# A feed-forward layer on eight cores: gate and up computed transposed, the activation no longer turned

## The chip, the cores and the metric

One Trainium2 chip, all eight cores. Each core runs the same program on its own 256 of 2048 tokens, with its own copy of the weights streamed from memory. Nothing is exchanged between cores. The metric is the time on the device of the slowest core, in microseconds.

## What is computed

One decoder layer in fp32. The mixer (short convolution, sliding-window attention and cross-attention into 256 memory tokens, concatenated and projected) adds to the residual x and gives y. The part that matters here follows it:

```
y   = x + merged @ w_out                        # (2048, 1024)
yn  = y * rsqrt(mean(y*y) + 1e-6) * norm_ffn     # rms_norm
h   = silu(yn @ w_gate) * (yn @ w_up)            # hidden width 2816
out = y + h @ w_down
```

## The kernel before

**Numbers.** fp32 products are made of three passes over operands split in two (`three_passes`, lines 152 to 156): a high part in a rounded type and the remainder, high x high, high x low, low x high. Weights come in *pieces* of 128 x 2048 fp32. SyncE loads piece i into one of four raw buffers, after `low(i - 4)`. ScalarE rounds it (`high(i)`, line 771, into one of three buffers, after TensorE has used piece i - 3), and VectorE makes the remainder (`low(i)`, line 1085). TensorE waits for that remainder (`wait_split`). Every engine works through an order written out by hand; a wait stops all that stands behind it on that engine.

**Tokens.** A core has T = 2 tiles of 128 tokens. y lies with tokens on the partitions (`m.y`). To multiply it with weights its 128 x 128 blocks are turned on TensorE into PSUM (`turn_y`, line 382 is the transpose). VectorE then multiplies by the gain `norm_ffn` into a staging buffer (`gain_turned`, line 1102), ScalarE rounds (`high_turned`, line 786), VectorE subtracts (`low_turned`, line 1109). The factor rstd of a token is applied later, to the products.

**Feed-forward.** The hidden width is cut into 11 pairs of 256 channels. For each pair there are two gate/up pieces (one for each half of the 1024 input channels; pieces 13 and 14 for pair 0, 15 and 16 for pair 1) and one piece of w_down (17 for pair 0). `gate_up(p, t, half)` has 12 matmuls, with the 128 x 128 block of y stationary and 512 columns of weights moving (256 of gate, 256 of up): tokens on the partitions, one PSUM bank for each tile. `silu` (line 934) and `hidden` (line 1264) apply rstd as a factor for each partition. The product has tokens on the partitions too, so `turn_hidden` (line 645) turns it on TensorE, two transposes for each tile. `high_hidden` (line 941) and `low_hidden` (line 1270) split it, and `down(p, t)` multiplies, 12 matmuls of 512 columns for each tile. TensorE's order is gate/up of pair p, then `down(p - 1, t)` and `turn_hidden(p, t)` for t = 0, 1; in pair 1 both `turn_hidden(0, t)` stand between the halves.

**Around the transition.** After attention the order on TensorE is `out_mem(0)` (12 matmuls), `mean_squares("mem1")`, `out_attn(1, 1)` (12), `turn_y(0)`, `out_mem(1)` (12), `gate_up(0, 0, 0)`, `turn_y(1)`, then the rest of pair 0. Each `add` on VectorE (line 1256) takes one product from PSUM, times its rstd, into y. `turn_y(t)` waits for the last adds of its tile. The rstd of a group is made by a chain of VectorE (`group_means`), ScalarE (`roots`, log and exp) and GpSimd (four Newton steps, lines 161 to 164). A similar chain makes y's rstd behind the squares of y (line 791). The convolution's channels are already computed the other way round (`conv_channels`): weights stationary, 256 or 258 tokens moving, and with them x's rstd as a row, made by `rstd_row` (line 504) with matmuls of ones against diagonals.

Of the kernel before, what the change touches and what calls it, by code (L numbers as in the profile page):

```python
# [7 lines left out]
F32 = mybir.dt.float32  # L8
F32R = mybir.dt.float32r
ALU = mybir.AluOpType  # L10
# [127 lines left out]
def bank_uses():  # L138

    order = {b: [] for b in range(8)}  # L140
    order[0] = ["x1a", "a0", "qT0"] + [f"p{j}" for j in range(0, 12, 2)] + ["y0a", "d00"]
# [3 lines left out]
    order[4] = ["x0a", "q2", "mqT"] + [f"s{j}" for j in range(0, 12, 2)] + ["attn10", "mem10"] + [f"gu{p}0" for p in range(1, PAIRS)]  # L145
    order[5] = ["x0b", "rB"] + [f"s{j}" for j in range(1, 12, 2)] + ["attn11", "mem11"] + [f"gu{p}1" for p in range(1, PAIRS)]
    order[6] = ["a1", "h0", "b0", "conv00", "conv01", "attn00", "mem00", "gu00"] + [f"hT{p}0" for p in range(PAIRS)]
    order[7] = ["a2", "kT", "c0", "kmT", "b1", "conv10", "conv11", "attn01", "mem01", "gu01"] + [f"hT{p}1" for p in range(PAIRS)]
# [30 lines left out]
def memory(nc, keep):  # L179
    def sb(name, shape, dt=F32):  # L180
# [36 lines left out]
                [("silu_gate", [P, T, 2 * P], F32), ("hidden", [P, T, 2 * P], F32)],  # L217
                [("conv_c", [P, CC, CTOK], F32), ("conv_u", [P, CC, CTOK], F32), ("conv_sum", [P, CC, TOK], F32),
                 ("conv_out", [P, CC, TOK], F32)])
    m.sg, m.hid, m.cr, m.u, m.cy, m.mixc = (o[n] for n in ("silu_gate", "hidden", "conv_c", "conv_u", "conv_sum", "conv_out"))  # L220
# [8 lines left out]
    m.r2B = sb("rstd_sq_row", [P, CTOK])  # L229

# [14 lines left out]
def build(nc, d, out):  # L245
    with ExitStack() as ctx:
# [27 lines left out]
        s.silu_ready, s.hh_ready, s.y_final, s.stored = sem("silu_ready"), sem("hh_ready"), sem("y_final"), sem("stored")  # L274
# [6 lines left out]
        TURNED = ["x1a", "x2a", "x1b", "x2b"] + [f"{tile}{half}" for tile in ("x0", "m0", "m1", "y0", "y1") for half in "ab"]  # L281
# [18 lines left out]
        ends.update({gu_piece(p, 1): f"gu{p}1" for p in range(PAIRS)})  # L300
# [25 lines left out]
        with nc.Block() as block:  # L326
# [46 lines left out]
            def _(pe):  # L373
# [233 lines left out]
                def out_mem(t):  # L607
# [3 lines left out]
                    for n in range(2):  # L611
                        out_part("mem", t, n, OUT_MEM, (6, 7), n * BANK)

                def turn_y(t):
                    for b in range(2):

                        U[f"mem{t}{b}"].wait_read(pe)
                        use = U[f"y{t}{'ab'[b]}"]
                        use.wait_free(pe)
                        turn(use, 4 * b, m.y[:, t, :])  # L620

                def gate_up(p, t, half):
                    i = gu_piece(p, half)
                    wait_split(pe, i)
# [3 lines left out]
                    if half == 0:  # L628
                        use.wait_free(pe)
                    for c in range(4):  # L630
                        at = slice(c * BANK, (c + 1) * BANK)
# [3 lines left out]
                    if half == 1:  # L635
                        done.then_inc(use.filled, 1)
                    elif t == T - 1:
                        done.then_inc(s.piece_used, 1)

                def turn_hidden(p, t):  # L640
                    U[f"gu{p}{t}"].wait_read(pe)
                    use = U[f"hT{p}{t}"]
                    use.wait_free(pe)
                    for c in range(2):
# [887 lines left out]
```

## Time and profile before

| | us |
|---|---|
| median of three runs | 324.58 (324.18 to 341.37) |
| the profiled execution | 323.54 |
| its span on the slowest core (core 5) | 321.7 |
| span of the other cores | 319.8 to 321.4 |
| granted TensorE clock, mean of a core | 0.988 to 0.995 |

The span is the time from the first to the last instruction on a core, 1.8 us less than the execution's own time. The page and all rows below are of core 5. PE is TensorE's matmuls, PEld its weight loads, DVE VectorE, ACT ScalarE, POOL GpSimd, SP SyncE. Records of matmuls overlap, since they are pipelined, so starts tell the pace and durations do not. In a row of a timeline, `[0.39 <-DVE ...]` is idle time before the instruction and what ended it. From 131.6 to 318.4 us the kernel is in the feed-forward stage proper.

### The profile page before, as it was taken

To read this page: it belongs to the slowest core of one execution; us is meant where nothing else is said; L and a number is where in the kernel's file an instruction comes from. 1 tells how busy PE (TensorE), PEld (TensorE's weight loads), DVE (VectorE), ACT (ScalarE), POOL (GpSimd) and SP (SyncE) were. 2 spreads that over 40 slices of the span, in tenths; PEclk is the share of its full clock that TensorE was granted. 3 is DMA by queue.
4 is the path that set the end of the run, shared out by engine and by line. 5 is a ranking of instruction groups with operands and counts; after the bars stand their busy time and mean duration, and the time that the engine had idled before them with its cause. 6 is when DMAs were issued, how large, how long until landed. Compare 5 with 4: busy or idle time off the path is not lost.

```text
span 321.7 us, 3956 instructions; the slowest of 8 cores (319.8 to 321.7 us)
## 1 busy us (share of the span) xinstructions
PE 305.9 (95%) x1505; PEld 246.6 (77%) x1505; DVE 184.2 (57%) x238; ACT 170.9 (53%) x269; POOL 18.2 (6%) x67
## 2 busy tenths in 40 slices
PE   6799999999678999999999999999999999999996
PEld 5578887898364788788888888888888888888884
DVE  0495894986938638946454544536455364454513
ACT  1388769898298855574425344353352534425310
POOL 1001312011021110000000000000000000000000
PEclk9999999999979999999999999999999999999999
DMA  6999994541130333338645546455463544630003
GB/s 78 334 304 334 336 344 131 201 175 58 72 132 19 125 120 131 132 130 269 249 136 197 195 141 231 152 176 217 141 252 132 209 182 152 238 133 0 2 0 130
DMA packets 8946, 53.82 MB, mean 167 GB/s; under 512 B 1120, under 2 KB 1248, under 8 KB 3040
## 3 DMA queue, kind: packets, MB, share of 16 engines
q1 hardware_dynamic: 8928, 53.58, 48.4%
q8 instruction: 12, 0.20, 0.2%
q14 instruction: 6, 0.05, 0.0%
HBM read 52.52 MB, written 1.05 MB: 167 GB/s over the span
## 4 chain that ended last, share of the span: by engine, by line
PE 76%; DVE 10%; ACT 6%; DMA 3%; issue 2%; SPq 2%; POOL 1%; DVEq 0%; ACTq 0%
PE bank L154 24%; PE bank L156 23%; PE bank L155 23%; DVE weights_low L1085 4%; DMA x_then_y<-in_x 3%; PE bank L382 2%; DVE probs L1175 2%; ACT probs L895 2%; PE bank L645 1%; DVE row_max L1180 1%; ACT weights_high L771 1%; SPq L345 1%; ACT probs_turned L906 1%; ACT probs L887 1%; PE bank L566 1%
## 5 line engine op out<-in xcount | busy, mean ns | idle before, releaser
L1085 DVE TENSOR_TENSOR weights_low<-weights_raw,weights_high 128x2048 fp32r<-128x2048 f32 x44 | 100.9, 2294 | 66.3 <-ACT weights_high L771 66.3
L771 ACT ACTIVATE weights_high<-weights_raw 128x2048 fp32r<-128x2048 f32 x44 | 84.0, 1911 | 31.7 <-PE bank L156 31.7
L154 PE MATMUL bank<-weights_high,y_high 128*128 128x512 f32 x176 | 70.5, 401 | 0.0
L156 PE MATMUL bank<-weights_high,y_low 128*128 128x512 f32 x176 | 69.5, 395 | 0.0
L155 PE MATMUL bank<-weights_low,y_high 128*128 128x512 f32 x176 | 69.5, 395 | 0.0
L156 PEld LDWEIGHTS bank<-weights_high,y_low 128*128 128x128 f32 x176 | 33.0, 187 | 8.1
L154 PEld LDWEIGHTS bank<-weights_high,y_high 128*128 128x128 f32 x176 | 33.0, 188 | 7.8 <-issue 0.3
L155 PEld LDWEIGHTS bank<-weights_low,y_high 128*128 128x128 f32 x176 | 33.0, 188 | 7.5
L154 PE MATMUL bank<-weights_high,hid_high 128*128 128x512 f32 x88 | 35.7, 406 | 0.0
L155 PE MATMUL bank<-weights_low,hid_high 128*128 128x512 f32 x88 | 34.7, 395 | 0.0
L156 PE MATMUL bank<-weights_high,hid_low 128*128 128x512 f32 x88 | 34.7, 395 | 0.0
L941 ACT ACTIVATE hid_high<-bank 128x256 fp32r<-128x256 f32 x22 | 8.4, 386 | 38.0 <-PE bank L645 38.0
L934 ACT ACTIVATE silu_gate<-bank,rstd_y 128x256 f32<-128x256 f32 x22 | 10.4, 475 | 31.2 <-PE bank L156 31.2
L1264 DVE SCALAR_TENSOR_TENSOR hidden<-bank,rstd_y,silu_gate 128x256 f32<-128x256 f32 x22 | 10.6, 481 | 17.4 <-ACT silu_gate L934 17.4
L1270 DVE TENSOR_TENSOR hid_low<-bank,hid_high 128x256 fp32r<-128x256 f32 x22 | 9.2, 422 | 18.8 <-ACT hid_high L941 18.7
L156 PEld LDWEIGHTS bank<-weights_high,hid_low 128*128 128x128 f32 x88 | 16.5, 187 | 4.0
L155 PEld LDWEIGHTS bank<-weights_low,hid_high 128*128 128x128 f32 x88 | 16.6, 188 | 3.5
L154 PEld LDWEIGHTS bank<-weights_high,hid_high 128*128 128x128 f32 x88 | 16.5, 188 | 3.5
L154 PE MATMUL bank<-weights_high,mix_high 128*128 128x512 f32 x32 | 13.9, 436 | 2.9 <-DVE mix_low L1245 2.9
L154 PE MATMUL bank<-weights_high,x_high 128*128 128x512 f32 (+1 forms) x40 | 15.9, 398 | 0.3 <-DVE x_low L1109 0.3
L156 PE MATMUL bank<-weights_high,x_low 128*128 128x512 f32 (+1 forms) x40 | 15.3, 383 | 0.0
L155 PE MATMUL bank<-weights_low,x_high 128*128 128x512 f32 (+1 forms) x40 | 15.3, 383 | 0.0
(199 smaller groups left out, 418.3 us busy)
## 6 DMA issues: line engine op xcount, KB each, us to landing
weights_raw<-in_pieces SPq DMA_DIRECT2D x45, 1024.0 KB, 5.3
mask<-in_masks SPq DMA_DIRECT2D x1, 1536.0 KB, 17.8
weights_raw<-in_pieces SPq DMA_DIRECT2D x4, 256.0 KB, 7.6
mem_rows<-in_mem SPq DMA_DIRECT2D x2, 512.0 KB, 16.3
out<-x_then_y SPq DMA_DIRECT2D x4, 256.0 KB, 2.1
x_then_y<-in_x SPq DMA_DIRECT2D x2, 256.0 KB, 6.1
x_then_y<-in_x SPq DMA_DIRECT2D x1, 512.0 KB, 8.8
halo_rows<-in_x SPq DMA_DIRECT2D x1, 512.0 KB, 12.0
```

The costliest lines, as they stand in the source:

```text
L154: pe.matmul(out, sh, mh, start=start, stop=False)
L155: pe.matmul(out, sh, ml, start=False, stop=False)
L156: return pe.matmul(out, sl, mh, start=False, stop=stop)
L382: last = pe.transpose(use[:, c * P:(c + 1) * P], of[:, (at + c) * P:(at + c + 1) * P], m.ident[:, :])
L771: act.activation(weights(m.wh, i), m.raw[:, i % RAW_SLOTS, :], ACT.Copy).then_inc(s.high_ready, 1)
L895: last = act.activation(m.pr[:, h + n, 0:KEYS], m.pr[:, h + n, 0:KEYS], ACT.Copy, scale=m.rr[:, h + n:h + n + 1])
L934: act.activation(m.sg[:, t, :], use[:, 0:2 * P], ACT.Silu, scale=m.r["y"][:, t:t + 1]).then_inc(s.silu_ready, 1)
L941: act.activation(m.hh[:, p % 2, :, own(t)], use[:, 0:2 * P].rearrange("p (c q) -> p c q", c=2), ACT.Copy).then_inc(s.hh_ready, 1)
L1085: dve.tensor_tensor(weights(m.wl, i), m.raw[:, i % RAW_SLOTS, :], weights(m.wh, i), ALU.subtract).then_inc(s.low_ready, 1)
L1175: last = dve.scalar_tensor_tensor(out=m.pr[:, h + n, 0:KEYS].rearrange("p (b k) -> p b k", b=2), in0=use[:, n * KEYS:(n + 1) * KEYS].rearr ...
L1264: dve.scalar_tensor_tensor(out=m.hid[:, t, :], in0=use[:, 2 * P:BANK], scalar=m.r["y"][:, t:t + 1], in1=m.sg[:, t, :], op0=ALU.mult, op1=A ...
L1270: dve.tensor_tensor(m.hl[:, p % 2, :, own(t)], use[:, 0:2 * P].rearrange("p (c q) -> p c q", c=2), m.hh[:, p % 2, :, own(t)], ALU.subtract ...
```

## The change

Gate and up are computed transposed: the 128 x 128 block of weights is stationary and all 256 tokens of y move, so hidden channels lie on the partitions. Each 512-column matmul becomes two of 256. A bank holds gate (`G`) or up (`U`) of a pair, for both tiles. The activation no longer needs turning: `turn_hidden` goes. rstd now varies along the columns, so a row of it is needed on all partitions: `y_diagonals` on VectorE, `y_rstd_row` on TensorE (in pair 1, behind the first 12 matmuls of gate), `take_y_row` on ScalarE. VectorE multiplies gate by the row (`scale_gate`), ScalarE applies Silu in SBUF, VectorE multiplies up by the row and then by Silu's result (`hidden`), ScalarE rounds, VectorE subtracts. Each works on 128 x 512 elements once a pair, where before each worked on 128 x 256 twice.

y is split straight from PSUM: ScalarE makes the high part with the gain as its factor in four copies of 128 x 128 (`high_y`), VectorE the remainder in four (`low_y`); the staging step goes. The order around the transition changes on TensorE, ScalarE and VectorE, and piece 15's high part now stands behind the roots of y.

```diff
-                def gate_up(p, t, half):
+                def gate_up(p, half, which, k):
                     i = gu_piece(p, half)
...
-                    use = U[f"gu{p}{t}"]
-                    if p == 0:
-                        pe.wait_ge(s.turned_low, turned(f"y{t}{'ab'[half]}"))
...
                     for c in range(4):
...
-                        done = three_passes(pe, use[:, :], m.yh[:, 4 * half + c, own(t)], m.yl[:, 4 * half + c, own(t)],
-                                            weights(m.wh, i)[:, at], weights(m.wl, i)[:, at],
-                                            half == 0 and c == 0, half == 1 and c == 3)
+                        if p == 0 and which == "G" and k == 0:
+                            pe.wait_ge(s.yl_ready, 4 * SPLIT_Y.index("y1" + "ab"[half]) + c + 1)
+                        at = c * BANK + 2 * P * "GU".index(which) + k * P
+                        done = three_passes(pe, use[:, k * TOK:(k + 1) * TOK], weights(m.wh, i)[:, at:at + P], weights(m.wl, i)[:, at:at + P],
+                                            m.yh[:, 4 * half + c, :], m.yl[:, 4 * half + c, :],
+                                            half == 0 and k == 0 and c == 0, half == 1 and k == 1 and c == 3)
...
-                def turn_hidden(p, t):
...
-                        last = pe.transpose(use[:, c * P:(c + 1) * P], m.hid[:, t, c * P:(c + 1) * P], m.ident[:, :])
+                def y_rstd_row():
+
+                    pe.wait_ge(s.ydiag_ready, 1)
+                    use = U["ry"]
+                    for t in range(T):
+                        last = pe.matmul(use[:, own(t)], m.ones[:, :], m.ydiag[:, t, :], start=True, stop=True)
...
-                    U[f"hT{p}{t}"].wait_read(pe)
+                    pe.wait_ge(s.hl_ready, p + 1)
...
-                out_mem(0)
+                out_mem(0, 0)
+                out_mem(0, 1)
                 mean_squares("mem1", (6, 7), MEAN_C, (1,))
+                out_mem(1, 0)
                 out_attn(1, 1)
-                turn_y(0)
-                out_mem(1)
-                gate_up(0, 0, 0)
-                turn_y(1)
-                gate_up(0, 0, 1)
-                gate_up(0, 1, 0)
-                gate_up(0, 1, 1)
+                turn_y(0, 0)
+                turn_y(1, 0)
+                out_mem(1, 1)
+                turn_y(0, 1)
+                gate_up(0, 0, "G", 0)
+                gate_up(0, 0, "G", 1)
+                turn_y(1, 1)
+                gate_up(0, 0, "U", 0)
+                gate_up(0, 0, "U", 1)
...
                 for p in range(1, PAIRS):
                     for half in range(2):
-                        for t in range(T):
-                            gate_up(p, t, half)
-                        if p == 1 and half == 0:
-                            for t in range(T):
-                                turn_hidden(0, t)
+                        for which in "GU":
+                            for k in range(2):
+                                if (p, half, which, k) == (1, 0, "G", 1):
+                                    y_rstd_row()
+                                gate_up(p, half, which, k)
                     for t in range(T):
                         down(p - 1, t)
-                        turn_hidden(p, t)
```

ScalarE, functions and order:

```diff
+                def high_y(name):
...
+                    for k in range(4):
+                        last = act.activation(m.yh[:, 4 * b + k, own(t)], use[:, k * P:(k + 1) * P], ACT.Copy,
+                                              scale=gain(G_FFN, 4 * b + k))
...
+                def silu(p):
+                    U[f"G{p}"].wait_read(act)
+                    act.activation(m.sg[:, :, :], m.sg[:, :, :], ACT.Silu).then_inc(s.silu_ready, 1)
...
                 high(14)
-                high_turned(m.yh, "y0a", own(0))
-                high_turned(m.yh, "y0b", own(0))
-                high(15)
-                high_turned(m.yh, "y1a", own(1))
-                high_turned(m.yh, "y1b", own(1))
+                high_y("y0a")
+                high_y("y1a")
+                high_y("y0b")
+                high_y("y1b")
...
                 roots("y")
-                silu(0, 0)
+                high(15)
                 high(16)
-                silu(0, 1)
-                high(17)
-                for t in range(T):
-                    high_hidden(0, t)
-                high(18)
+                take_y_row()
+                silu(0)
+                high_hidden(0)
                 for p in range(1, PAIRS):
 
-                    for i in ([] if p == 1 else [3 * p + 14, 3 * p + 15]):
+                    for i in range(3 * p + 14, 3 * p + 16):
                         if i < PIECES:
                             high(i)
-                    for t in range(T):
-                        silu(p, t)
+                    silu(p)
                     if 3 * p + 16 < PIECES:
                         high(3 * p + 16)
-                    for t in range(T):
-                        high_hidden(p, t)
+                    high_hidden(p)
```

VectorE:

```diff
+                def scale_gate(p):
...
+                    dve.tensor_tensor(m.sg[:, :, :], by_token(use[:, :]), row(), ALU.mult).then_inc(use.emptied, 1)
+
+                def hidden(p):
...
+                    dve.tensor_tensor(m.us[:, :, :], by_token(use[:, :]), row(), ALU.mult).then_inc(use.emptied, 1)
...
+                    dve.tensor_tensor(m.hid[:, :, :], m.us[:, :, :], m.sg[:, :, :], ALU.mult).then_inc(s.hid_ready, 1)
...
                 low(13)
                 group_means("mem1")
+                add("mem", 1, 0, "attn")
                 add("attn", 1, 1, "conv")
-                split_turned(m.yl, m.yh, "y0", own(0), G_FFN)
+                low_y("y0a")
+                low_y("y1a")
+                add("mem", 1, 1, "attn")
                 low(14)
-                add("mem", 1, 0, "attn")
-                add("mem", 1, 1, "attn")
-                split_turned(m.yl, m.yh, "y1", own(1), G_FFN)
-                low(15)
+                low_y("y0b")
+                low_y("y1b")
                 dve.wait_ge(s.squared, SQUARES.index("y") + 1)
                 mean("y", D)
-                dve.wait_ge(s.newton_done, root("y"))
-                hidden(0, 0)
+                low(15)
+                y_diagonals()
                 low(16)
-                hidden(0, 1)
-                low(17)
-                for t in range(T):
-                    low_hidden(0, t)
-                low(18)
+                scale_gate(0)
+                hidden(0)
+                low_hidden(0)
                 for p in range(1, PAIRS):
-                    for i in ([] if p == 1 else [3 * p + 14, 3 * p + 15]):
-                        if i < PIECES:
-                            low(i)
-                    for t in range(T):
-                        hidden(p, t)
+                    if 3 * p + 14 < PIECES:
+                        low(3 * p + 14)
+                    scale_gate(p)
+                    if 3 * p + 15 < PIECES:
+                        low(3 * p + 15)
+                    hidden(p)
                     if 3 * p + 16 < PIECES:
                         low(3 * p + 16)
-                    for t in range(T):
-                        low_hidden(p, t)
+                    low_hidden(p)
```

## Rows read from the trace of the kernel before

**Rows 1.** The page, part 1: busy us of each engine, share, instructions.
```profile
PE 305.9 (95%) x1505; PEld 246.6 (77%) x1505; DVE 184.2 (57%) x238; ACT 170.9 (53%) x269; POOL 18.2 (6%) x67
```

**Rows 2.** Waits of TensorE: line, waited for, us in total, times, longest.
```profile
PE bank L154 <- DVE mix_low L1245: 2.9, 1, 2.9
...
PE bank L382 <- DVE x_then_y L1256: 0.4, 1, 0.4
```

**Rows 3.** Windows: us, busy of PE, PEld, DVE, ACT, POOL, clock, DMA share, GB/s.
```profile
59.00:65.00 6.00, 6.00 (x51) 5.96 (x50) 5.83 (x13) 5.91 (x13) 0.00 (x0) 1.00 0.45 168
...
90.00:94.00 4.00, 3.50 (x11) 2.98 (x12) 2.08 (x8) 4.00 (x12) 0.90 (x1) 0.60 0.50 209
...
157.70:174.92 17.22, 17.22 (x79) 13.84 (x78) 8.52 (x7) 7.25 (x7) 0.00 (x0) 1.00 0.52 184
```

**Rows 4.** Timeline of TensorE, 58 matmuls of 512 columns, first and last: start, us.
```profile
132.19 0.39 PE L156 MATMUL bank<-weights_high,y_low 128*128 128x512 f32 x1
...
145.49 0.39 PE L156 MATMUL bank<-weights_high,y_low 128*128 128x512 f32 x1
```

**Rows 5.** Timeline of TensorE, 23 matmuls of 256 columns, first and last.
```profile
75.46 0.28 PE L155 MATMUL bank<-x_low,weights_high 128*128 128x256 f32 x1
...
78.07 0.27 PE L156 MATMUL bank<-x_high,weights_low 128*128 128x256 f32 x1
```

**Rows 6.** Timeline of TensorE, first matmuls of pairs 2 and 3.
```profile
157.70 0.48 PE L154 MATMUL bank<-weights_high,y_high 128*128 128x512 f32 x1
...
174.92 0.48 PE L154 MATMUL bank<-weights_high,y_high 128*128 128x512 f32 x1
```

**Rows 7.** Timeline of TensorE, x's row of rstd (an fp32 matmul is recorded twice).
```profile
43.29 0.69 PE L504 MATMUL bank<-rstd_diagonals,ones 128*128 128x128 f32 x4
```

**Rows 8.** Timeline of TensorE from turn_y(0) to turn_hidden(0).
```profile
123.45 1.03 PE L382 MATMUL bank<-ident,x_then_y 128*128 128x128 f32 x8
124.24 0.48 PE L154 MATMUL bank<-weights_high,mix_high 128*128 128x512 f32 x1
...
129.78 0.40 PE L156 MATMUL bank<-weights_high,y_low 128*128 128x512 f32 x1
130.57 1.31 PE L382 MATMUL bank<-ident,x_then_y 128*128 128x128 f32 x8 [0.39 <-DVE x_then_y L1256]
131.64 0.48 PE L154 MATMUL bank<-weights_high,y_high 128*128 128x512 f32 x1
...
145.72 0.60 PE L645 MATMUL bank<-ident,hidden 128*128 128x128 f32 x4
```

**Rows 9.** Groups of VectorE by line and shape: count, busy us, mean ns, idle before.
```profile
L1085 DVE TENSOR_TENSOR weights_low<-weights_raw,weights_high 128x2048 fp32r<-128x2048 f32 x44 | 100.9, 2294 | 66.3 <-ACT weights_high L771 66.3
L1264 DVE SCALAR_TENSOR_TENSOR hidden<-bank,rstd_y,silu_gate 128x256 f32<-128x256 f32 x22 | 10.6, 481 | 17.4 <-ACT silu_gate L934 17.4
...
L1090 DVE TENSOR_TENSOR weights_low<-weights_raw,weights_high 128x512 fp32r<-128x512 f32 x8 | 5.3, 690 | 2.6 <-ACT weights_high L780 2.5
...
L1238 DVE SCALAR_TENSOR_TENSOR mix_low<-bank,cols,mix_high 128x128 fp32r<-128x128 f32 x12 | 3.4, 342 | 1.1 <-ACT mix_high L916 1.1
...
L1256 DVE SCALAR_TENSOR_TENSOR x_then_y<-bank,rstd_mem,x_then_y 128x512 f32<-128x512 f32 x4 | 2.9, 747 | 0.8 <-PE bank L156 0.6
```

**Rows 10.** Groups of ScalarE by line and shape.
```profile
L791 ACT ACTIVATE probs<-x_then_y 128x1024 f32<-128x1024 f32 x4 | 4.2, 1051 | 0.0
...
L916 ACT ACTIVATE mix_high<-bank,cols 128x128 fp32r<-128x128 f32 x12 | 3.6, 387 | 0.0
...
L786 ACT ACTIVATE y_high<-mem_kv 128x512 fp32r<-128x512 f32 x4 | 2.4, 624 | 2.7 <-DVE mem_kv L1102 2.7
```

**Rows 11.** Timelines of GpSimd and ScalarE in the transition.
```profile
124.88 0.19 POOL L164 TENSOR_TENSOR rstd_mem<-rstd_mem,log_mem 128x1 f32<-128x1 f32 x1
...
123.90 1.90 ACT L771 ACTIVATE weights_high<-weights_raw 128x2048 fp32r<-128x2048 f32 x1
...
137.92 1.28 ACT L934 ACT_TABLE_LOAD   x1 [1.16 <-POOL rstd_y L164]
```

More of the change, by code:

```diff
@@ L140, in bank_uses @@
     order = {b: [] for b in range(8)}
-    order[0] = ["x1a", "a0", "qT0"] + [f"p{j}" for j in range(0, 12, 2)] + ["y0a", "d00"]
+    order[0] = ["x1a", "a0", "qT0"] + [f"p{j}" for j in range(0, 12, 2)] + ["y0a", "ry", "d00"]
     order[1] = ["x1b", "q1", "qT1"] + [f"p{j}" for j in range(1, 12, 2)] + ["y0b", "d01"]
@@ L144, in bank_uses @@
     order[3] = ["x2b", "m0b", "m1b", "kv1", "c1", "stat_conv", "stat_attn0", "stat_attn1", "stat_mem0", "stat_mem1", "y1b", "d11"]
[L145 to L148, printed above, removed]
+    order[4] = ["x0a", "q2", "mqT"] + [f"s{j}" for j in range(0, 12, 2)] + ["attn10", "mem10"] + [f"G{p}" for p in range(1, PAIRS, 2)]
+    order[5] = ["x0b", "rB"] + [f"s{j}" for j in range(1, 12, 2)] + ["attn11", "mem11"] + [f"U{p}" for p in range(1, PAIRS, 2)]
+    order[6] = ["a1", "h0", "b0", "conv00", "conv01", "attn00", "mem00"] + [f"G{p}" for p in range(0, PAIRS, 2)]
+    order[7] = ["a2", "kT", "c0", "kmT", "b1", "conv10", "conv11", "attn01", "mem01"] + [f"U{p}" for p in range(0, PAIRS, 2)]
     return order
@@ L279, in build @@
         SQUARES = ["x", "k", "q", "xm", "km", "y"]
-        TURNED = ["x1a", "x2a", "x1b", "x2b"] + [f"{tile}{half}" for tile in ("x0", "m0", "m1", "y0", "y1") for half in "ab"]
+        TURNED = ["x1a", "x2a", "x1b", "x2b"] + [f"{tile}{half}" for tile in ("x0", "m0", "m1") for half in "ab"]
+        SPLIT_Y = ["y0a", "y1a", "y0b", "y1b"]
         MIX = ["conv", "attn0", "attn1", "mem0", "mem1"]
@@ L610, in out_mem @@
                     U[f"mpv{t}"].wait_read(pe)
[L611 to L620, printed above, removed]
-                def gate_up(p, t, half):
-                    i = gu_piece(p, half)
-                    wait_split(pe, i)
-                    use = U[f"gu{p}{t}"]
-                    if p == 0:
-                        pe.wait_ge(s.turned_low, turned(f"y{t}{'ab'[half]}"))
-                    if half == 0:
+                    out_part("mem", t, n, OUT_MEM, (6, 7), n * BANK)
@@ L629, in gate_up, with turn_y @@
+                def turn_y(t, b):
+                    U[f"mem{t}{b}"].wait_read(pe)
+                    use = U[f"y{t}{'ab'[b]}"]
+                    use.wait_free(pe)
+                    turn(use, 4 * b, m.y[:, t, :])
+                def gate_up(p, half, which, k):
+                    i = gu_piece(p, half)
+                    use = U[f"{which}{p}"]
+                    if which == "G" and k == 0:
+                        wait_split(pe, i)
+                    if half == 0 and k == 0:
                         use.wait_free(pe)
@@ L1267, in low_hidden, with low_y @@
-                def low_hidden(p, t):
-                    use = U[f"hT{p}{t}"]
-                    dve.wait_ge(s.hh_ready, T * p + t + 1)
-                    dve.tensor_tensor(m.hl[:, p % 2, :, own(t)], use[:, 0:2 * P].rearrange("p (c q) -> p c q", c=2),
-                                      m.hh[:, p % 2, :, own(t)], ALU.subtract).then_inc(use.emptied, 1)
+                def low_y(name):
+                    use, b, t = U[name], "ab".index(name[-1]), int(name[1])
+                    dve.wait_ge(s.yh_ready, SPLIT_Y.index(name) + 1)
+                    for k in range(4):
+                        dve.scalar_tensor_tensor(out=m.yl[:, 4 * b + k, own(t)], in0=use[:, k * P:(k + 1) * P],
+                                                 scalar=gain(G_FFN, 4 * b + k), in1=m.yh[:, 4 * b + k, own(t)],
+                                                 op0=ALU.mult, op1=ALU.subtract).then_inc(s.yl_ready, 1)
@@ new lines, in y_diagonals, with by_token, row @@
+                def y_diagonals():
+                    dve.wait_ge(s.newton_done, root("y"))
+                    for t in range(T):
+                        last = dve.tensor_scalar(m.ydiag[:, t, :], m.ident[:, :], m.r["y"][:, t:t + 1], None, ALU.mult)
+                    last.then_inc(s.ydiag_ready, 1)
+                def by_token(a):
+                    return a.rearrange("p (c q) -> p c q", c=2)
+                def row():
+                    return m.yB.unsqueeze(1).to_broadcast([P, 2, TOK])
```

70 lines of the change are left out of this document (39 added, 31 removed).

## The prediction

> **What bounds the kernel now.** I read the page's first part, the waits of TensorE, its windows and then its timeline, because a mean busy share of 95% can hide stretches with other limits. TensorE is busy 305.9 us, 95% of the span of 321.7 [rows 1]. The list of its waits names only 0.4 us in the stretch that the change touches; the large waits lie before 91 us, where nothing is changed [rows 2]. In the windows of the feed-forward stage TensorE has no gap, at clock 1.00, while VectorE works 8.52 and ScalarE 7.25 us of 17.22 [rows 3]. So from about 131 us on the time is a count of TensorE's instructions times their pitch, and VectorE and ScalarE only have to keep their due times.
>
> **The pitch of the matmuls.** Durations overlap, so I take starts. From 132.19 to 145.49 lie 57 steps with 512 moving columns: 13.30 / 57 = 0.2333 us each [rows 4]. The new form, weights stationary and 256 columns of activation moving, is what the convolution's B projection does already: from 75.46 to 78.07 lie 22 steps, 0.1186 us each [rows 5]. Two of them replace one of 512 columns: 0.2373 against 0.2333. Gate and up have 176 x 3 = 528 matmuls of 512 columns, which become 1056: 528 x 0.0040 = **+2.1 us**. The bounds: starts are read to 0.01 us, over 22 steps 0.0005 each, so 0.5 us on 1056; and 0 if the excess is not there in long stretches. So 0 to 2.6; I take 2.1, since the row is of the exact form.
> The Trainium skill speaks against the change here: by "TensorE: Matmul & The Clock Gate", section "Back-to-back issue gap", a matmul's spacing in a stream with weight loads is set by both, about 81 ns at 128 columns and 131 ns at 512. An estimate on that line gives 98 ns at 256, so 65 ns more for each one split, and +34 us in all. By that rule the trace does not agree: the rows give 4 ns. I keep the rows.
>
> **The transposes of the activation.** They leave TensorE: 44, two for each pair and tile. From 157.70 to 174.92 a pair takes 17.22 us, of which 72 x 0.2333 = 16.80 are matmuls, so its four transposes cost 0.42 [rows 6]. Eleven pairs: **-4.6 us**.
>
> **The row of y's rstd** is new on TensorE: two fp32 matmuls in pair 1. The same form at 43.29 is busy 0.69 us, with an end that overlaps what comes next [rows 7]: **+0.5 us** (0.3 to 0.7).
>
> **The transition (120 to 141 us)** is reordered; here the terms can go either way. Before, out_mem(1) is whole and two stretches of stall follow: gate_up(0, 0, 0) ends at 129.78 + 0.23 = 130.01, the next matmul starts at 131.64, and the eight transposes between cost 0.79 by those of 123.45 to 124.24: 0.84 us lost. Pair 1 begins at 145.72 - 24 x 0.2333 = 140.12 [rows 8]. After, step by step from the rows [rows 8 to 11]:
> - TensorE: turn_y began at 123.45; out_mem(1, 0), six matmuls, now stands ahead of it, so turn_y(0, 0) runs from 124.85 to 125.25. turn_y(1, 0) needs the add of mem10, which needs mem1's rstd from GpSimd at 124.88 + 0.19 = 125.07 [rows 11] (its chain starts behind piece 13's remainder, as before). VectorE's add (L1256, 0.75) runs 125.15 to 125.9, so TensorE stalls 0.7 us. The add of attn11 follows to 126.55, and out_mem(1, 1) writes the bank that it empties: 0.15 us more, and it runs 126.6 to 128.0; turn_y(0, 1) to 128.5.
> - ScalarE: piece 14 from 123.90 to 125.8, then per half of a y tile four copies out of PSUM with a gain, an estimate of 1.1 us, four of L916's 0.387 that overlap by 0.1: y0a to 127.0, y1a to 128.1. VectorE's four subtractions, L1238's 0.342 overlapping by as much, are 1.1: y0a to 128.1, y1a's first at 128.5 and then one each 0.26. gate_up waits by chunk, and a chunk lasts 3 x 0.119 = 0.36, so it runs from 128.55 without a stall behind that.
> - VectorE goes on with mem11's add (to 129.9, needed by turn_y(1, 1) at 131.5), piece 14's remainder (to 132.05) and the b halves (turn_y(1, 1) ends at 132.05, y1b's copies on ScalarE at 133.25, its first subtraction at 133.65); half 1 of pair 0 is due at 134.9. Nothing stalls. Pair 0 has 96 matmuls of 0.1186 and ends at 140.6.
> - Piece 15 is now behind the roots of y: the squares follow y1b's copies, 133.2 to 135.5 (two of L791's 1.05 with their reads), mean and roots to 136.2, high(15) to 138.0, its remainder to 140.3, due at 140.6: only 0.3 us of cover. Each us that this chain is later than 140.6 stalls the whole of TensorE, since everything behind it is queued there.
> So pair 1 starts at 140.6 instead of 140.12, 0.5 later, of which 0.2 is pair 0's part of the 2.1 above: **+0.3 us**. Bounds: -0.8, if all stalls go, and +2, if the piece's chain or the a halves come 1.7 later than worked out.
>
> **Behind the row.** VectorE's order is diagonals, piece 16's remainder, scale_gate(0). The remainder ends at 143.0; the row is filled at 142.7 and copied by 143.1 (256 columns, under the 0.63 that L786 takes for 512). It then goes on one path: scale_gate 0.69 (143.85), the table load 1.28 and Silu 0.63 (145.8), hidden 0.69 (146.55), high 0.63, low 0.69 (147.95); piece 17's high follows high_hidden on ScalarE (149.0) and its low 2.29 ends at 151.35 [rows 9 to 11]; 128x512 operations are priced by L1090 on VectorE and L786 on ScalarE. down(0) is due at 140.6 + 11.4 + 0.5 = 152.5: cover 1.15 us, so the cost is nothing. What is queued behind on VectorE is piece 18 (to 154.3), due at 152.5 + 24 x 0.2333 = 158.1. If the cover is gone, each us late at down(0) is one us, paid once.
>
> **Steady pairs.** VectorE has four 128x512 operations of 0.69 instead of two of 0.48 and two smaller ones: some 1 us more, so 9.5 of 17.0 a pair [rows 3, 9]; ScalarE has two of 0.63 instead of four smaller ones. The staging buffers are single, but each is used once a pair. The nearest due time is the next pair's first piece: its remainder now stands behind scale_gate(p), which waits for G, full 24 x 0.1186 = 2.85 us before the pair's end; low then ends about 0.1 us after that end and is due 5.6 us later. hidden(p) and low_hidden(p) are due a whole pair later, at the last pair 5.6 us later where they need 2.8. All covered. SP's loads wait on low(i-4): pieces 18 and 19 start 2 and 4 us later, piece 19 at 140.3; a piece is 1.05 MB, 5.7 us at the window's 184 GB/s [rows 3], and high(19) cannot start before 152.5. Covered.
>
> **Sum.** -4.6 + 2.1 + 0.5 + 0.3 = **-1.7 us**. Span 321.7 becomes 320.0, and the profiled execution's 323.54 becomes 321.8. The shown runs of before have a median of 324.58, 1.0 above their profiled one, which would make it 322.9. I forecast 322.6, nearer to the median.
>
> **Rivals.**
> 1. The gain is lost in the transition. For: two due times with 0.3 and 1.15 us of cover, and a wait on GpSimd put ahead of the transposes. A gap of 2.9 us ahead of 90.50 was followed by a clock of 0.60 over 4 us [rows 2, 3]. With 2 us late and 1.5 us of slow clock: 322.6 + 3.5 = 326.1. Against: each worked wait is under 1 us. Chance 0.12.
> 2. The weight loads become the limit, the other side. In the 256-column windows the loader is busy 5.96 of 6.00 us against 13.84 of 17.22 with 512 columns [rows 3]. If the pitch rises in stretches of 11 us, a pair's worth, where the trace has 6 us at most, each ns on 1056 matmuls is 1.06 us. It is slower by 2% (6.5 us) from 8.2 / 1056 = 8 ns on, a pitch of 0.1264; at 0.130 the time is 322.6 + 12 = 334.6. Against: no part of [rows 5]'s stretch lags, and the clock is 1.00 in the like one from 59 to 65 us [rows 3]. Chance 0.04.
> The Trainium skill's rule on the spacing (TensorE page, section as above) is this rival at its extreme, the +34 us worked out there.
> 3. All stalls of the transition go and the short matmuls cost nothing more: -4.6 + 0.5 - 0.8 = -4.9, so 319.4. For: only the order was worked out. Against: mem1's rstd at 125.07 is fixed. Chance 0.06.
> 4. The change does not do what it says, that is, the transposes were hidden in the matmuls: +2.1 + 0.5 + 0.3 = 2.9, 327.2. Against: the starts in [rows 6]. Chance 0.02.
> Forecast 0.76.
>
> **How the numbers follow.** The likeliest case spans its terms' bounds, 321.0 to 324.5; taking in the nearer half of rivals 1 and 3 gives 320.8 to 325.2. About 2% is what a measurement of this kernel tells from no change. Only rival 2 is slower by that, and a worse form of rival 1: 0.05; faster needs -6.5, more than all gains together: 0.02; within 0.93.
>
> **What the changed profile would show.** Right: no L645; 1056 matmuls of 256 columns with a pitch of 0.1186; a pair of 17.0 us; a stall near 0.7 us ahead of turn_y(1, 0) and next to none at pair 1 and down(0). Wrong: a wait of TensorE on weights_low at pair 1's or down(0)'s start, a wait on y_low ahead of gate_up, or a pitch above 0.12. A clock below 1.00 in the pairs would overturn all of it.

## The result, and the profile after

Over 20 runs each the changed kernel takes 323.16 us (median) against 324.88. Four of the runs before are of a slower state of the chip (340 to 354 us), and the ratio leaves them out: it is 0.9957, 95% interval 0.9941 to 0.9973, so the changed kernel is 1.4 us faster (0.9 to 1.9). Forecast were 1.7 us less and 322.6 us. The gain is clear of noise and far inside 2%.

The span of the profiled execution went the other way, 321.7 to 322.6 us. That is a matter of the start, not of the change: the slowest core is now core 6, and it reaches mem1's squares (the matmuls of `mean_squares("mem1")`) at 122.38 us, where core 5 was at 120.21 before. Core 6 before had been there at 118.47. Among the eight cores that point lies between 118.11 and 120.21 us before and between 118.38 and 122.38 after. On core 6 after, the first long waits of TensorE are for loads of x (2.9 and 2.4 us, ahead of 8.70 and 15.58); how much of the spread they make was not worked out. From that point on the cores agree: to the last matmul it is 197.96 to 197.98 us on all eight before, and 196.67 to 196.70 after. So every comparison of traces below counts from the start of mem1's squares, on the slowest core: to the last matmul it was 318.18 - 120.21 = 197.97 us before and is 319.08 - 122.38 = 196.70 after, 1.27 less, which agrees with the timed runs. In the runs below too the eight cores agree, within 0.15 us, in all but one, a_squares_twice.

The page of after, part 1, answers [rows 1]; VectorE is busier as forecast:

```profile
PE 305.3 (95%) x1993; PEld 271.0 (84%) x1993; DVE 193.8 (60%) x248; ACT 169.6 (53%) x260; POOL 18.2 (6%) x67
```

The groups of TensorE by line and shape: name and shapes, count, busy us, mean ns, idle before. The 1056 matmuls of 256 columns are there, L645's transposes of the activation are not.

```profile
L154 PE MATMUL bank<-y_high,weights_high 128*128 128x256 f32 x352 | 99.2, 282 | 0.9 <-DVE y_low L1277 0.9
L156 PE MATMUL bank<-y_high,weights_low 128*128 128x256 f32 x352 | 98.9, 281 | 0.0
L155 PE MATMUL bank<-y_low,weights_high 128*128 128x256 f32 x352 | 98.9, 281 | 0.0
```

The one idle time in these groups is new: 0.9 us, ended by y_low. The window of pair 2, which answers the last of [rows 3] (busy of PE, PEld, DVE, ACT, POOL; clock, DMA share, GB/s):

```profile
161.08:178.03 16.95, 16.95 (x121) 15.86 (x120) 9.40 (x7) 6.90 (x5) 0.00 (x0) 1.00 0.57 197
```

A pair takes 16.95 to 16.97 us in turn (16.96 in the mean) instead of 17.22, without a gap, at clock 1.00. VectorE has 9.40 us of work (forecast 9.5).

The timeline of TensorE through the transition, which answers [rows 8]:

```profile
122.38 0.50 PE L585 MATMUL bank<-cols,mix_sq 128*128 128x1 f32 x4
...
127.02 0.60 PE L387 MATMUL bank<-ident,x_then_y 128*128 128x128 f32 x4
128.08 0.66 PE L387 MATMUL bank<-ident,x_then_y 128*128 128x128 f32 x4 [0.46 <-DVE x_then_y L1270]
128.83 0.47 PE L154 MATMUL bank<-weights_high,mix_high 128*128 128x512 f32 x1
...
130.29 0.60 PE L387 MATMUL bank<-ident,x_then_y 128*128 128x128 f32 x4
131.78 0.36 PE L154 MATMUL bank<-y_high,weights_high 128*128 128x256 f32 x1 [0.89 <-DVE y_low L1277]
...
134.70 0.60 PE L387 MATMUL bank<-ident,x_then_y 128*128 128x128 f32 x4
135.06 0.36 PE L154 MATMUL bank<-y_high,weights_high 128*128 128x256 f32 x1
...
143.65 0.30 PE L154 MATMUL bank<-y_high,weights_high 128*128 128x256 f32 x1
...
145.09 0.61 PE L650 MATMUL bank<-rstd_diagonals,ones 128*128 128x128 f32 x4
145.45 0.36 PE L154 MATMUL bank<-y_high,weights_high 128*128 128x256 f32 x1
```

Four transposes without a wait take 0.36 us to the start of the matmul behind them (134.70 to 135.06), and 0.43 where four more follow (0.79 for eight in [rows 8]). So turn_y(1, 0) starts 0.63 us late (128.08 against 127.45), out_mem(1, 1) 0.39 late (128.83 against 128.44), and gate_up(0, 0, "G", 0) 1.13 late (131.78 against 130.65): 2.15 us of stalls, against 0.84 before, so 1.3 more. (The idle times in brackets are shorter, since a matmul's recorded duration reaches beyond the start of the next.) Pair 1 starts at 143.65, 21.27 us behind mem1's squares; before it was 140.12 - 120.21 = 19.91. That is 1.36 us later, of which 0.16 is pair 0's share of the slower pitch: the transition costs +1.2 us. That is the 1.3 of stalls, less 0.1 in the steps where one kind of matmul follows another.

The first of these waits is the forecast one: VectorE's add of mem10 waits for GpSimd.

```profile
127.27 0.75 DVE L1270 SCALAR_TENSOR_TENSOR x_then_y<-bank,rstd_mem,x_then_y 128x512 f32<-128x512 f32 x1 [1.58 <-POOL rstd_mem L164]
```

What made the last wait so long is in the timeline of ScalarE. Before, piece 14's high part ran at once behind the roots of mem1 ([rows 11], 123.90, 3.69 us behind the squares). After, it waits:

```profile
127.28 1.91 ACT L784 ACTIVATE weights_high<-weights_raw 128x2048 fp32r<-128x2048 f32 x1 [1.11 <-PE bank L156]
129.09 3.19 ACT L943 ACTIVATE y_high<-bank,cols 128x128 fp32r<-128x128 f32 x12
```

It starts 4.90 us behind the squares, 1.21 later, and the releaser is a matmul. `high(14)` overwrites the buffer of piece 11 = 14 - 3, and piece 11 is used up by out_attn(1, 1). With out_mem(1, 0) put ahead of it that ends six matmuls, 1.4 us, later. The four copies of y0a and then of y1a are queued behind `high(14)`, VectorE's subtractions behind those, and gate_up behind them.

The account from mem1's squares on:

| term | forecast | measured | where |
|---|---|---|---|
| transposes of the activation | -4.6 | -4.7 | below; doubling them cost 4.85 |
| pitch of 256 columns | +2.1 | +1.8 | 16.96 - 16.80 = 0.16 a pair, 11 pairs |
| row of y's rstd | +0.5 | +0.44 | 0.36 to the next start, and 0.08 behind it |
| transition | +0.3 | +1.2 | as above |
| sum | -1.7 | -1.3 | trace; -1.4 timed |

The first line is what the others leave: from pair 1's start to the last matmul it was 178.06 us before and is 175.43 after, 2.63 less, though ten pairs at the new pitch (+1.6) and the row (+0.44) stand in it.

### The profile page after: what moved, and what is told of

Read it like the earlier page. It is cut to its first block, busy times and chain, and to the rows that moved or that the text cites. A ratio compares the mean times of both kernels' runs of the same rounds, so it can differ in the third digit from the quotient of the medians.

```text
span 322.6 us, 4880 instructions; the slowest of 8 cores (318.7 to 322.6 us)
## 1 busy us (share of the span) xinstructions
PE 305.3 (95%) x1993; PEld 271.0 (84%) x1993; DVE 193.8 (60%) x248; ACT 169.6 (53%) x260; POOL 18.2 (6%) x67
## 4 chain that ended last, share of the span: by engine, by line
PE 80%; DVE 8%; ACT 4%; DMA 3%; issue 1%; SPq 1%; POOL 1%; DVEq 0%; ACTq 0%
PE bank L154 25%; PE bank L155 25%; PE bank L156 25%; DMA x_then_y<-in_x 3%; DVE weights_low L1099 2%; PE bank L387 2%; DVE probs L1189 2%; DVE row_max L1194 1%; ACT weights_high L784 1%; ACT probs L908 1%; PE bank L571 1%; PE bank L544 1%; PE bank L558 1%; ACT probs L897 1%; DVE conv_sum L1232 1%
## 5 line engine op out<-in xcount | busy, mean ns | idle before, releaser
L154 PE MATMUL bank<-y_high,weights_high 128*128 128x256 f32 x352 | 99.2, 282 | 0.9 <-DVE y_low L1277 0.9
L156 PE MATMUL bank<-y_high,weights_low 128*128 128x256 f32 x352 | 98.9, 281 | 0.0
L155 PE MATMUL bank<-y_low,weights_high 128*128 128x256 f32 x352 | 98.9, 281 | 0.0
L154 PEld LDWEIGHTS bank<-y_high,weights_high 128*128 128x128 f32 x352 | 66.3, 188 | 1.5 <-issue 1.1
L155 PEld LDWEIGHTS bank<-y_low,weights_high 128*128 128x128 f32 x352 | 66.3, 188 | 0.4
L156 PEld LDWEIGHTS bank<-y_high,weights_low 128*128 128x128 f32 x352 | 66.3, 188 | 0.0
L1300 DVE TENSOR_TENSOR silu_gate<-bank,rstd_row 128x512 f32<-128x512 f32 x11 | 7.6, 691 | 38.0 <-PE bank L156 38.0
L954 ACT ACTIVATE silu_gate<-silu_gate 128x512 f32<-128x512 f32 x11 | 7.0, 633 | 15.5 <-DVE silu_gate L1300 15.5
L154 PE MATMUL bank<-x_high,weights_high 128*128 128x258 f32 (+1 forms) x48 | 13.9, 289 | 0.1
L156 PE MATMUL bank<-x_high,weights_low 128*128 128x258 f32 (+1 forms) x48 | 13.5, 282 | 0.0
```

The lines of the kernel that those rows point to most:

```text
L154: pe.matmul(out, sh, mh, start=start, stop=False)
L155: pe.matmul(out, sh, ml, start=False, stop=False)
L156: return pe.matmul(out, sl, mh, start=False, stop=stop)
L954: act.activation(m.sg[:, :, :], m.sg[:, :, :], ACT.Silu).then_inc(s.silu_ready, 1)
L1300: dve.tensor_tensor(m.sg[:, :, :], by_token(use[:, :]), row(), ALU.mult).then_inc(use.emptied, 1)
```

## The experiments

All ratios are against the kernel before.

**1. The transposes doubled, in the kernel before.**

```diff
-                    for c in range(2):
+                    for c in (0, 1, 0, 1):
                         last = pe.transpose(use[:, c * P:(c + 1) * P], m.hid[:, t, c * P:(c + 1) * P], m.ident[:, :])
```

> The kernel before, with each of the 44 transposes of the activation done twice; the output is unchanged. Theory (each transpose stands in TensorE's stream at its full 0.105 us, as a pair's 17.22 us against 72 pitches shows): a pair takes 17.64 us and the kernel 4.6 us more, about +1.4%. Rival (part of what a pair takes beyond its matmuls is a wait or the switch between kinds of matmul, which doubling does not double): +2 to +3 us.

Measured: 1.0157 (1.0126 to 1.0187), +5.1 us (4.1 to 6.1). From mem1's squares (121.95) to the last matmul (324.77) it is 202.82 us, 4.85 more than before. TensorE's timeline, a whole pair from its first matmul to the next pair's:

```profile
160.32 0.48 PE L154 MATMUL bank<-weights_high,y_high 128*128 128x512 f32 x1
...
174.40 0.60 PE L645 MATMUL bank<-ident,hidden 128*128 128x128 f32 x4
...
177.99 0.48 PE L154 MATMUL bank<-weights_high,y_high 128*128 128x512 f32 x1
```

17.67 us against 17.22 in [rows 6]: the four extra transposes cost 0.45, the four that were there 0.42. None of it is hidden, and the rival falls: rival 4 of the prediction with it.

**2. The matmuls split in two, in the kernel before.**

```diff
-                        at = slice(c * BANK, (c + 1) * BANK)
-                        done = three_passes(pe, use[:, :], m.yh[...], m.yl[...], weights(m.wh, i)[:, at], weights(m.wl, i)[:, at], ...)
+                        for k in range(2):
+                            at = slice(c * BANK + k * 2 * P, c * BANK + (k + 1) * 2 * P)
+                            done = three_passes(pe, use[:, k * 2 * P:(k + 1) * 2 * P], m.yh[...], m.yl[...], weights(m.wh, i)[:, at], weights(m.wl, i)[:, at], ...)
```

> The kernel before, with each gate/up matmul of 512 columns made as two of 256 with the same stationary block loaded twice: 528 matmuls become 1056, nothing else changes. Theory: two steps of 0.1186 us for one of 0.2333, +2.1 us, about +0.6%. Rival (a matmul pays for its weight load beyond the columns, as the Trainium skill's line of spacings over columns has it): +34 us. Rival (no excess in long stretches): 0.

Measured: 1.0001 (0.9982 to 1.0019), 0 us (-0.6 to +0.6); from the squares (120.60) to the end (318.84) 198.24 us, 0.27 more. A pair:

```profile
158.24 0.37 PE L154 MATMUL bank<-weights_high,y_high 128*128 128x256 f32 x1
...
175.48 0.37 PE L154 MATMUL bank<-weights_high,y_high 128*128 128x256 f32 x1
```

17.24 us, 0.02 more than with 512 columns. My own expectation of +2.1 falls too: twice as many matmuls and weight loads cost next to nothing by themselves. The estimate of +34 us, on a line through the spacings of 81 ns at 128 columns and 131 ns at 512 that the Trainium skill gives ("TensorE: Matmul & The Clock Gate", section "Back-to-back issue gap"), does not agree with this run, which measures none.

So the 0.16 us a pair that the changed kernel pays comes with something else that the change does: the blocks of weights stand and the activation moves.

**3. The order of the three passes, in the changed kernel.**

```diff
     pe.matmul(out, sh, mh, start=start, stop=False)
-    pe.matmul(out, sh, ml, start=False, stop=False)
-    return pe.matmul(out, sl, mh, start=False, stop=stop)
+    pe.matmul(out, sl, mh, start=False, stop=False)
+    return pe.matmul(out, sh, ml, start=False, stop=stop)
```

> The changed kernel with the three passes in another order: high x high, low x high, high x low in the order of stationary operands high, low, high, so that no two matmuls in a row load the same block (now the second pass loads the first's again). In the changed kernel a pair takes 16.96 us, 0.16 more than 72 pitches of 512 columns; the split alone, in b_split_512, gave 0.02. Theory A (the excess comes with the moved operand's role, whatever the order): 16.96 a pair stays, within 0.03. Theory B (it comes with loading the same block twice in a row): the pair falls to about 16.84. The order of the sums changes the last bits of the result only.

One execution of 323.00 us. From the first matmul of pair 2 to that of pair 3:

```profile
159.56 0.28 PE L154 MATMUL bank<-y_high,weights_high 128*128 128x256 f32 x1
...
176.51 0.28 PE L154 MATMUL bank<-y_high,weights_high 128*128 128x256 f32 x1
```

16.95 us, as in the changed kernel. So it is not that a block is loaded twice in a row. What in the exchange of the operands makes the step 0.1183 us, where half of 0.2333 would be 0.1167, stays open.

**4. out_attn(1, 1) first again, in the changed kernel.**

```diff
-                out_mem(1, 0)
                 out_attn(1, 1)
+                out_mem(1, 0)
```

> The changed kernel, with out_attn(1, 1) again ahead of out_mem(1, 0) on TensorE; nothing else moves. Theory (the stall of 0.89 us ahead of gate_up comes from piece 14's high part, which waits until out_attn(1, 1) has used piece 11, and that now ends six matmuls = 1.4 us later): high(14) starts about 1.1 us earlier, the stall at gate_up falls to under 0.1 us, the time by 1.0 us against the changed kernel. Rival (the four small copies and four small subtractions per half are what is late): the stall stays above 0.6 us and the time falls by less than 0.3.

Timed: 0.9954 (0.9929 to 0.9978), which cannot tell a gain of 1 us from none. The trace can: `high(14)` starts at 126.87, 3.70 us behind the squares (123.17), as in the kernel before, and gate_up follows the transposes at once:

```profile
128.92 0.66 PE L387 MATMUL bank<-ident,x_then_y 128*128 128x128 f32 x4 [0.51 <-DVE x_then_y L1270]
...
131.14 0.60 PE L387 MATMUL bank<-ident,x_then_y 128*128 128x128 f32 x4
131.50 0.37 PE L154 MATMUL bank<-y_high,weights_high 128*128 128x256 f32 x1
```

From the squares to gate_up 8.33 us instead of 9.40, and to the last matmul 195.63 instead of 196.70: 1.07 less, on the expectation. The eight small copies and subtractions are as many as before and hold nothing up.

**5. The same wait taken off the path in another way.**

```diff
-                high(14)
                 high_y("y0a")
                 high_y("y1a")
+                high(14)
                 high_y("y0b")
```

> The changed kernel, with ScalarE's high(14) behind y0a's and y1a's high parts instead of ahead of them; TensorE and VectorE keep their order. The same wait is taken off the path in another way than in a_attn_first: out_attn(1, 1) still ends 1.4 us later, but nothing of y's a halves is queued behind high(14). Theory: the 0.89 us stall ahead of gate_up is gone, from mem1's squares to pair 1 20.2 us instead of 21.27, and nothing new waits on piece 14. Rival (the small copies and subtractions themselves are late): the stall stays above 0.5 us.

Measured: 0.9927 (0.9900 to 0.9953), 2.4 us under the kernel before. TensorE's timeline:

```profile
129.34 0.60 PE L387 MATMUL bank<-ident,x_then_y 128*128 128x128 f32 x4
129.69 0.37 PE L154 MATMUL bank<-y_high,weights_high 128*128 128x256 f32 x1
```

The stall ahead of gate_up is gone; gate_up comes 8.27 us behind the squares (121.42), the last matmul 195.56, 1.14 less than in the changed kernel. Two edits that share only the release of `high(14)`'s queue give the same 1.1 us. So the release of piece 11's buffer is shown as the cause of the missed part of the transition.

**6. The cover at pair 1.** Here cover is the time from the end of a piece's remainder to the start of the matmul that needs it. First the chain to piece 15's remainder was made 2.3 us longer:

```diff
+                steps.then_wait(square_y(0))
+                steps.then_wait(square_y(1))
                 steps.then_wait(square_y(0))
                 square_y(1).then_inc(s.squared, 1)
```

> The changed kernel with the squares of y computed twice on ScalarE, the same result. It delays the chain to piece 15's remainder by the 2.3 us of a second set. Theory (that chain has 0.15 us of cover at pair 1 and each us beyond stalls all of TensorE): a wait of TensorE on weights_low of 2.1 us at pair 1's start, pair 1 at 23.4 us behind mem1's squares instead of 21.27, and +2.1 us in the time. Rival (piece 15 has slack that the profile does not show, or the stall is won back in pair 1): pair 1 starts at most 1 us later and the time is within 0.5.

Measured: 1.0106 (1.0075 to 1.0138), against 0.9957 for the changed kernel: +1.5%, some 4.8 us and more than twice the expected 2.1. TensorE's timeline at pair 1 on the slowest core (core 5), and the windows around it:

```profile
146.03 0.38 PE L154 MATMUL bank<-y_high,weights_high 128*128 128x256 f32 x1 [2.11 <-DVE weights_low L1101]
146.25 0.34 PE L155 MATMUL bank<-y_low,weights_high 128*128 128x256 f32 x1
146.39 0.41 PE L156 MATMUL bank<-y_high,weights_low 128*128 128x256 f32 x1
146.60 0.41 PE L154 MATMUL bank<-y_high,weights_high 128*128 128x256 f32 x1
...
148.52 1.06 PE L650 MATMUL bank<-rstd_diagonals,ones 128*128 128x128 f32 x4
149.23 0.56 PE L154 MATMUL bank<-y_high,weights_high 128*128 128x256 f32 x1
```

```profile
140.00:144.00 4.00, 3.92 (x34) 3.71 (x32) 0.49 (x2) 3.72 (x6) 0.78 (x4) 1.00 0.00 0
...
146.00:150.00 4.00, 3.98 (x20) 3.98 (x21) 2.56 (x3) 0.39 (x1) 0.00 (x0) 0.57 0.58 217
```

The wait is the expected one, on weights_low: pair 1 starts 2.29 us later than in the changed kernel (23.56 behind the squares against 21.27). But behind it the granted clock is 0.57, mostly its lower level of 1.2 GHz, and the steps are 0.213 us instead of 0.118. From the squares (122.47) to the end (323.06) it is 200.59 us, 3.89 more than in the changed kernel.

The other cores show that the slow clock does not have to follow. All eight have the same stall (2.10 to 2.13 us of idle time). On cores 5, 6 and 7 the clock falls behind it, to 0.55 to 0.63 over 3 us, and they take 200.59 to 200.64 us. On cores 0 to 4 it stays at 1.00, and they take 199.04 to 199.07. Core 1:

```profile
142.07 0.39 PE L154 MATMUL bank<-y_high,weights_high 128*128 128x256 f32 x1 [2.11 <-DVE weights_low L1101]
```

```profile
142.00:145.00 3.00, 2.93 (x25) 2.94 (x26) 2.96 (x5) 0.75 (x2) 0.00 (x0) 1.00 0.65 188
```

So the late piece costs 2.4 us on every core, near the expected 2.1, and the slow clock another 1.5 on three of the eight. The time is that of the slowest core, so it can pay both, and how many cores lose the clock in the three further timed runs is not known. The expectation had the mechanism and missed the second price. Why three cores lose the clock and five do not stays open.

Then the opposite, piece 15 brought forward:

```diff
                 high_y("y0b")
+                high(15)
                 high_y("y1b")
...
                 roots("y")
-                high(15)
...
+                low(15)
                 dve.wait_ge(s.squared, SQUARES.index("y") + 1)
                 mean("y", D)
-                low(15)
```

> The changed kernel with high(15) in ScalarE's gap between y0b and y1b and low(15) ahead of y's mean on VectorE; nothing else. Theory (low(15) ends just ahead of its due time, so it costs nothing as it stands): pair 1 starts as in the changed kernel, 21.27 us behind mem1's squares, and the time is the same within 0.2 us; low(15) then ends some 3.5 us ahead of its due time. Rival (pair 1's start is held by low(15)): 0.3 us or more earlier.

One execution of 323.27 us. From the squares (121.00) to the last matmul (317.67) it is 196.67 us, against 196.70: nothing, as expected. VectorE has piece 15's remainder done at 138.46, behind a start of 136.18; pair 1 starts at 142.28, 12 matmuls ahead of the row at 143.70. Cover went from 0.15 to 3.8 us.

**7. The transition put right.** First try:

```diff
-                out_mem(1, 0)
                 out_attn(1, 1)
+                out_mem(1, 0)
...
-                low(13)
                 group_means("mem1")
-                add("mem", 1, 0, "attn")
+                low(13)
                 add("attn", 1, 1, "conv")
+                add("mem", 1, 0, "attn")
```

and piece 15 as in a_15_early.

> The changed kernel with out_attn(1, 1) ahead of out_mem(1, 0) on TensorE, mem1's mean ahead of piece 13's remainder and attn11's add ahead of mem10's on VectorE, and piece 15's high part in ScalarE's gap between y0b and y1b with its remainder ahead of y's mean. Theory (the transition's stalls are order alone: 0.6 us at turn_y(1, 0) by GpSimd's chain behind piece 13, 0.3 by the bank of attn11, 1.05 at gate_up by piece 14): turn_y(1, 0) follows turn_y(0, 0) at once, gate_up waits at most 0.4 us, pair 1 starts 1.6 us earlier relative to mem1's squares, and the time is 1.6 us under the changed kernel, 3.0 under the kernel before (0.991). Rival (another chain, y's rstd or the row, takes the wait over in pair 1): the start of pair 1 moves but down(0) stalls, and less than 0.8 us is gained.

Measured: 0.9941 (0.9916 to 0.9965); from the squares (121.94) to the end it is 195.41 us, 1.29 less than in the changed kernel instead of 1.6. What is missing is a wait that I had declared gone:

```profile
127.69 0.66 PE L387 MATMUL bank<-ident,x_then_y 128*128 128x128 f32 x4 [0.51 <-DVE x_then_y L1270]
```

```profile
126.89 0.75 DVE L1270 SCALAR_TENSOR_TENSOR x_then_y<-bank,rstd_mem,x_then_y 128x512 f32<-128x512 f32 x1 [0.65 <-PE bank L156]
```

GpSimd is early now, but turn_y(1, 0) follows out_mem(1, 0) with only turn_y(0, 0) between, so the add on VectorE, which has to follow the matmuls, lies on the path. Second try, with out_mem(1, 0) left ahead of out_attn(1, 1), mem1's mean ahead of piece 13, and `high(14)` behind y1a and piece 15 ahead of the squares:

```diff
-                low(13)
                 group_means("mem1")
+                low(13)
                 add("mem", 1, 0, "attn")
...
-                high(14)
                 high_y("y0a")
                 high_y("y1a")
+                high(14)
                 high_y("y0b")
                 high_y("y1b")
+                high(15)
...
                 roots("y")
-                high(15)
```

and `low(15)` ahead of y's mean as in a_15_early.

> The changed kernel with three moves: mem1's mean ahead of piece 13's remainder on VectorE, high(14) behind y1a's high part on ScalarE, and piece 15 ahead of y's squares and mean. out_mem(1, 0) stays ahead of out_attn(1, 1) on TensorE, so that a matmul group lies between mem10 and the transposes that need its add, which a_mean_first_15_early had lost. Theory: turn_y(1, 0) waits less than 0.1 us, gate_up starts 7.7 us behind mem1's squares instead of 9.4, pair 1 at 19.6 instead of 21.27, and the time is 1.7 us under the changed kernel, about 0.990 of the kernel before. Rival (the wait moves on to piece 14's or 15's remainder, which now come later): half 1 of pair 0 or pair 1 waits on weights_low, and under 1 us is gained.

Measured: 0.9898 (0.9874 to 0.9922), 321.26 us, 3.3 us under the kernel before and the best of this study; its interval does not touch the changed kernel's. The trace:

```profile
121.51 0.50 PE L585 MATMUL bank<-cols,mix_sq 128*128 128x1 f32 x4
126.15 1.04 PE L387 MATMUL bank<-ident,x_then_y 128*128 128x128 f32 x8
127.34 0.47 PE L154 MATMUL bank<-weights_high,mix_high 128*128 128x512 f32 x1 [0.16 <-DVE x_then_y L1270]
128.82 0.60 PE L387 MATMUL bank<-ident,x_then_y 128*128 128x128 f32 x4
129.49 0.36 PE L154 MATMUL bank<-y_high,weights_high 128*128 128x256 f32 x1
```

Both halves of the transposes run without a wait (x8 in one piece), gate_up starts 7.98 us behind the squares (expected 7.7, before this edit 9.40), and the last matmul comes after 195.27 us, 1.43 less than in the changed kernel. Two small waits are left, 0.3 us more than the 1.7 allowed for: 0.4 us for the bank that attn11's add empties (without a wait the matmul behind the eight transposes would start at 126.15 + 0.79 = 126.94, and it starts at 127.34), and 0.3 ahead of gate_up (128.82 + 0.36 = 129.18 against 129.49).

## Why the prediction was right, and where it was not

- **The limit.** Right. TensorE has no gap in the pairs and takes every us that it is spared or given.
- **Transposes, -4.6.** Right (-4.7), and shown by doubling them (+4.85 in the trace).
- **Pitch, +2.1.** Right in sign, 0.3 too high: 0.16 a pair, +1.8. The reason given for it was wrong in part: I had it as the price of more, shorter matmuls, and the split alone costs 0.02 a pair. The row of the convolution had the right form (weights stationary) and so gave nearly the right number, without the reason. Its step of 0.1186 came from 22 steps with starts read to 0.01 us; over the 96 matmuls of a pair the pitch is 0.1183.
- **Row, +0.5.** 0.44.
- **Transition, +0.3.** This is the step that failed: "ScalarE: piece 14 from 123.90 to 125.8". I took the start of `high(14)` from the old timeline as if it hung only on the roots ahead of it on its own queue. It also waits for out_attn(1, 1), which in the old order had just ended (its last matmul starts at 123.22), so that no wait was to be seen; the new order moves it by 1.4 us. Measured +1.2, with gate_up 1.13 late where the forecast had no stall; with the wait taken away 1.07 of it goes (a_attn_first) or 1.14 (a_high14_late). A wait of TensorE on y_low ahead of gate_up was among the signs that the prediction named for being wrong. The other two waits were forecast: 0.7 and 0.15, measured 0.63 and 0.39.
- **Covers.** Piece 15 at pair 1: forecast 0.3, measured 0.15; the whole chain slid along with the late start of pair 0. down(0): forecast 1.15; piece 17's remainder ends at 151.36 + 2.29 = 153.65 and down(0) starts at 155.47, so 1.8. Both held.
- **Steady pairs, loads.** No wait, 16.95 us (forecast 17.0).
- **Rivals.** 1 (the transition eats the gain) came true in part: the transition took 0.9 us more than forecast, half of the gain of 1.7, without the slow clock. Its price was nearly right: 2 us late and 1.5 of slow clock, against 2.4 and 1.5 on the slowest core of a_squares_twice. 2 (weight loads as the limit) falls: in b_split_512 the loader is busy 16.05 of 17.24 us at 0.02 us more for a pair, and in the changed kernel 15.86 of 16.95 at a pitch below the forecast one. Whether the loads have a part in the unexplained 0.16 us a pair is not shown. 3 did not happen in this order of work; a_all_early comes 1.4 us closer to it. 4 falls by b_turn_twice.

Two misses, +0.9 in the transition and -0.3 in the pitch, partly cancel; that the sum of -1.7 came so near the measured -1.3 (-1.4 timed) is owed to that too, and in part it is luck.

## What to carry to other kernels

When an instruction is moved, look up not only what it waits for but what waits for *it to be done with a buffer*, on every engine. A wait that ended just before its turn shows no idle time in the old trace, and is the one that a reordering brings out. In a stage where one engine has no gap, count its instructions times a pitch read from starts; that gave every steady term to 0.3 us, and the same method on an order written by hand gives the covers. A cover of 0.15 us is as good as 3.8 until something ahead of it slips; then the slip is paid in full (2.4 us here), and it may cost a stretch of slow clock on top (1.5 us on three of eight cores).

## What the runs showed of the hardware that I had not expected

- An idle time of 2.11 us on TensorE, at clock 1.00 before it, was followed on three of eight cores by some 3 us with steps of 0.213 instead of 0.118 us, which cost them 1.5 us; on the other five the same idle time was followed by clock 1.00. Behind the idle times of 0.89 and 0.46 us in the changed kernel the steps stay short (0.12 behind 131.78), and all eight of its cores take the same 196.7 us.
- Splitting each matmul of 512 columns in two of 256 with the block loaded once more for the second half: +0.02 us on 17.22 for a pair.
- Exchanging the operands, weights stationary instead of the activation, at the same shapes: 16.96 against 16.80 us for the same products of a pair (transposes left out), and no change with the order of the passes. The cause is open.
